# Differential attention, head norm and output projection in one stage, head norms of the projections without GpSimd, and modulation chunks moved into the feed-forward network

## The chip, the cores and the metric

The kernel runs on one core of a Trainium2 chip. The time is the device time of one execution in microseconds (us); the median of three runs of the kernel before is 2350.9 us (2348.88 to 2352.54). A core has TensorE (PE, matrix products into PSUM), VectorE (DVE), ScalarE (ACT), GpSimd (POOL) and a sync engine (SP) that only issues transfers here; each works through its own instructions in order, and semaphores tie them together.

## The reference, cut to what matters

A token sequence of 256 rows (S) with 1024 columns (D) goes through two transformer blocks, then a further block with a delta network and expert lookup that the change does not touch. Each of the first two blocks is:

```
mod = silu(c) @ ada_w[i] + ada_b[i]                  # 6 rows of 1024: the modulation
sh_a, sc_a, g_a, sh_f, sc_f, g_f = split(mod, 6)
h = rms_norm(x, attn_norm[i]) * (1 + sc_a) + sh_a
y = sparse_mixer(h, ...)  or  diff_mixer(h, ...)      # block 0 or block 1
x = x + g_a * y
h = rms_norm(x, ffn_norm[i]) * (1 + sc_f) + sh_f
x = x + g_f * swiglu(h, ...)                          # (silu(h @ w_gate) * (h @ w_up)) @ w_down
```

and the mixer of block 1, the differential attention, for 8 heads with two query-key pairs of 64 columns and values of 128:

```
q, k, v = split(h @ w_in, 3)                          # 1024 columns each
q, k = rope(rms_norm(q, q_norm)), rope(rms_norm(k, k_norm))    # by heads of 64
p = softmax(q @ k.T / 8, causal)                      # two maps per head
a = p[0] - lam * p[1]
o = rms_norm(a @ v, out_norm) * (1 - lam_init)        # by heads of 128
y = o @ w_out
```

## The kernel before, in words

The program is a chain of stages with a barrier behind each. Around the change they are, with their place in the profiled execution: proj0 (46 to 127), the projection of block 0 with head norm and rotation; turn0, its transposition; cmp (136 to 204), the compression of keys and values by a small network whose 4 MB of weights are `w1`; block 0's attention, output and feed-forward stages; norm1 (492 to 505); proj1 (505 to 591), the projection of block 1; turn1; diff (598 to 637), the differential attention; onorm1, its head norm; oturn1, a transposition; out1 (654 to 686), the output projection with the residual; fnorm1 (to 698) and ffn1 (698 to 891), the feed-forward network of block 1.

Products are made exact enough by splitting each operand into a rounded part (`_hi`, made by ACT) and a remainder (`_lo`, made by DVE) and multiplying three times. So every weight chunk takes a load by SP, a rounding on ACT and a subtraction on DVE before PE can use it.

A head norm in `project_heads` (from L752) goes so: DVE and ACT copy the product out of PSUM to `z` (L863, L903), ACT squares, DVE takes the mean, ACT the root, DVE the reciprocal; then GpSimd scales (L915), applies the gain (L919) and rotates (L928 to L933) in place.

The modulation of the next block needs a product of one row with 24 weight chunks of 1 MB ("ada", 128x8x256). This is done beside other stages by `Modulation` (from L130): SP loads a chunk into one of two buffers (L163), and DVE folds it into a row of 2048 columns by one multiply-add (L178). Chunks 0 to 7 of the third block's modulation are folded twice, into `main_mod` and `main_modc`. `load` of chunk number n (from the stage's first) waits until fold n−2 is done.

ffn1 (`swiglu`, from L1486) works in 22 tiles of 128 hidden columns. For tile i, PE computes gate and up (48 products with 256 columns, L1551 to L1553) from `u`, a weight piece of 1 MB, and later adds the down product (12 products with 512 columns) from `v`, 0.5 MB. u and v have rings of three buffers. ACT rounds u(i+2) and v(i+1) in tile i (L1586, L1592), DVE computes the coefficients of tile i (L1628 to L1634), the remainders of u(i+2) and v(i+1) (L1612, L1617), and then a fold (L178). SP issues, for each index i from 3, u(i) (once remainder i−3 is done), v(i), and an ada chunk. Before, ada number i−2 is issued at index i and fold number i−1 is done in tile i.

Of the kernel before, what the change touches and what calls it, by code (L numbers as in the profile page):

```python
# [15 lines left out]
P = 128  # L16
# [735 lines left out]
def project_heads(nc, k, name, chunks, heads, feed, z, ada):  # L752
# [4 lines left out]
    with Stage(nc, name) as st:  # L757
# [3 lines left out]
        most = max(n for _, n, _ in heads)  # L761
        known = []
        for _, _, gain in heads:
            if not any(gain is g for g in known):
                known.append(gain)
        h_hi, h_lo = k["h_hi"], k["h_lo"]
# [4 lines left out]
        rot = [st.sb(f"rot{i}", [P, TT, most, HALF]) for i in range(4)]  # L771
        psum = st.ps("psum", [P, 4, CW])
        w_hi_ready, w_split, product, taken, moved = (st.sem(n) for n in (
            "w_hi_ready", "w_split", "product", "taken", "moved"))
        gains_loaded, squared, mean_ready, root_ready, factor_ready, rotated, dve_done = (st.sem(n) for n in (
            "gains_loaded", "squared", "mean_ready", "root_ready", "factor_ready", "rotated", "dve_done"))
        scaled = st.sem("scaled")
        jobs = [(j, t) for j in range(len(chunks)) for t in range(TT)]
        block = st.block()

        def folds_at(j):
            of = len(chunks)
            return folds[j * len(folds) // of:(j + 1) * len(folds) // of]
# [11 lines left out]
        def roped(j):  # L795
            col, n, _ = heads[j]
            return z[:, :, col:col + n * HEAD]

        @block.sync
        def _(sp):  # L800
            for g, gain in enumerate(known):
                sp.dma_start(gains[:, g, :], gain.partition_broadcast(P)).then_inc(gains_loaded, 16)
            for j in range(len(chunks)):
                if j >= ring:
                    sp.wait_ge(w_split, PIECES + j - ring)
                    feed.load(sp, j)
                for chunk in folds_at(j):
                    beside.load(sp, chunk)
                if j == 0:
                    beside.load_bias(sp)  # L810

        @block.tensor
        def _(pe):
            for n, (j, t) in enumerate(jobs):
# [16 lines left out]
        def _(dve):  # L831
            def low_w(j):
# [5 lines left out]
            def mean(j):  # L838
                n = heads[j][1]
                dve.wait_ge(squared, j + 1)  # L840
                s = ss[:, j % 2, :, 0:n]
                if j >= 2:
                    dve.wait_ge(scaled, j - 1)
                dve.tensor_reduce(s, in_heads(sq[:, :, 0:n * HEAD], n), AX.X, ALU.add).then_inc(dve_done, 1)
                dve.wait_ge(dve_done, j + 1)
                dve.tensor_scalar(s, s, 1.0 / HEAD, EPS, ALU.mult, ALU.add).then_inc(mean_ready, 1)

            def factor(j):
                n = heads[j][1]
                s = ss[:, j % 2, :, 0:n]  # L850
                dve.wait_ge(root_ready, j + 1)
                dve.reciprocal(s, s).then_inc(factor_ready, 1)

            low_w(0)
            for j in range(len(chunks) + 1):
# [4 lines left out]
                if j < len(chunks):  # L860
                    col, width = chunks[j][1:]
                    dve.wait_ge(product, TT * j + 1)
                    dve.tensor_copy(z[:, 0, col:col + width], psum[:, TT * j % 4, 0:width]).then_inc(taken, 1)  # L863
                if 1 <= j <= len(heads):
                    factor(j - 1)
                if j < len(chunks):
                    for chunk in folds_at(j):
                        beside.fold(dve, chunk)

        @block.scalar  # L870
        def _(act):
# [7 lines left out]
            def square(j):  # L879
                n = heads[j][1]  # L880
                act.wait_ge(taken, j + 1)
                act.wait_ge(moved, j + 1)
                if j >= 1:
                    act.wait_ge(mean_ready, j)
                act.activation(sq[:, :, 0:n * HEAD], roped(j), ACT.Square).then_inc(squared, 1)

            def root(j):
                n = heads[j][1]
                act.wait_ge(mean_ready, j + 1)
                s = ss[:, j % 2, :, 0:n]  # L890
                act.activation(s, s, ACT.Sqrt).then_inc(root_ready, 1)

            high_w(0)
            for j in range(len(chunks) + 1):
                if j + 1 < len(chunks):
                    high_w(j + 1)
                if 1 <= j <= len(heads):
                    square(j - 1)
                    root(j - 1)
                if j < len(chunks):  # L900
                    col, width = chunks[j][1:]
                    act.wait_ge(product, TT * j + 2)
                    act.copy(z[:, 1, col:col + width], psum[:, (TT * j + 1) % 4, 0:width]).then_inc(moved, 1)  # L903

        @block.gpsimd
        def _(pool):
            step = InOrder(pool, rotated)
            beside.zero(pool)
            pool.wait_ge(gains_loaded, 16 * len(known))
            for j, (_, n, gain) in enumerate(heads):  # L910
                at = [g is gain for g in known].index(True)
                wide = [P, TT, n, HEAD]
                v = in_heads(roped(j), n)
                pool.wait_ge(factor_ready, j + 1)
                pool.tensor_tensor(v, v, ss[:, j % 2, :, 0:n].unsqueeze(3).broadcast_to(wide), ALU.mult  # L915
                                   ).then_inc(scaled, 1)
                pool.wait_ge(scaled, j + 1)
                for t in range(TT):
                    last = pool.tensor_tensor(v[:, t], v[:, t], gains[:, at, :].unsqueeze(1).broadcast_to([P, n, HEAD]),  # L919
                                              ALU.mult)  # L920
                    step(last)
                narrow = [P, TT, n, HALF]
# [2260 lines left out]
```

## Time and profile before

| | |
|---|---|
| median of 3 runs | 2350.9 us |
| profiled execution | 2355.41 us, its span 2353.0 us |
| mean granted PE clock | 0.925 |
| PE busy | 2045.8 us (87%) |
| DVE busy | 1638.3 us (70%) |
| ACT busy | 943.4 us (40%) |
| POOL busy | 231.3 us (10%) |

Times in the views count from the span's start. An instruction's row gives its start, its duration, engine, line, operation and names (out<-in); in brackets stands how long the engine was idle just before, and what ended that. The duration includes a little overlap with the next instruction, so from start to start is the pitch. "PEclk" is the granted clock as a share of 2.4 GHz.

### The profile page before, as it was taken

The numbers are of one execution on the slowest core, as the hardware profiler recorded it, in microseconds if no ns is written. First come the engines' busy times: TensorE is split into PE (matmuls) and PEld (weight loads), VectorE is DVE, ScalarE is ACT, GpSimd is POOL, SyncE is SP. The second block draws the span as 40 slices with busy tenths as digits, with TensorE's granted clock in tenths as the row PEclk, the third lists the DMA queues.
The fourth block names the chain that finished last, engine by engine and source line by source line (L and its number), as shares of the span: only waits on it lengthen the run. The fifth ranks groups of instructions, "written<-read, shape, count | busy, mean of one in ns | idle before, by whom it ended". The sixth has DMA issues, their size and how long they took to land. (4 is left out here: it accounts for less than half of the span.)

```text
span 2353.0 us, 41512 instructions
## 1 busy us (share of the span) xinstructions
PE 2045.8 (87%) x16568; PEld 1824.8 (78%) x16568; DVE 1638.3 (70%) x2708; ACT 943.4 (40%) x1393; POOL 231.3 (10%) x245
## 2 busy tenths in 40 slices
PE   8956799988569996988887979999778999999996
PEld 4955589968469995878776858999656778999996
DVE  3747778867778866774465662889996777666665
ACT  2304443333443333332343643444563334444443
POOL 1910000029000002420000300000000000000000
PEclk9956999999789998997898979999999999999998
DMA  8573488843148852320000034776005666555553
GB/s 279 210 181 108 148 306 317 303 163 126 40 163 310 306 214 92 113 86 19 2 4 3 10 127 155 227 228 220 24 0 181 213 223 221 191 183 193 180 196 134
DMA packets 163175, 376.42 MB, mean 160 GB/s; under 512 B 12586, under 2 KB 107562, under 8 KB 150954
## 3 DMA queue, kind: packets, MB, share of 16 engines
q1 hardware_dynamic: 153778, 365.50, 45.0%
q10 hardware_dynamic: 9218, 8.40, 1.0%
q8 instruction: 128, 2.10, 0.4%
q14 instruction: 51, 0.42, 0.1%
HBM read 362.85 MB, written 11.01 MB: 159 GB/s over the span
## 5 line engine op out<-in xcount | busy, mean ns | idle before, releaser
L1375 DVE TENSOR_TENSOR experts_v_lo<-experts_v,experts_v_hi 128x1024 fp32r<-128x1024 f32 x128 | 156.8, 1225 | 94.7 <-ACT experts_v_hi L1349 94.2
L1349 ACT CAST experts_v_hi<-experts_v 128x1024 fp32r<-128x1024 f32 x128 | 134.3, 1049 | 217.3 <-PE experts_py L1327 111.6
L1323 PE MATMUL experts_py<-experts_v_hi,experts_c_hi 128*128 128x512 f32 x512 | 204.1, 399 | 17.0 <-DVE experts_v_lo L1375 16.2
L1551 PE MATMUL ffn_pa<-all_h_hi,ffn_u_hi 128*128 128x256 f32 x704 | 199.0, 283 | 6.1 <-DVE ffn_u_lo L1612 6.1
L1324 PE MATMUL experts_py<-experts_v_lo,experts_c_hi 128*128 128x512 f32 x512 | 201.5, 394 | 0.0
L1552 PE MATMUL ffn_pa<-all_h_lo,ffn_u_hi 128*128 128x256 f32 x704 | 198.5, 282 | 0.0
L1553 PE MATMUL ffn_pa<-all_h_hi,ffn_u_lo 128*128 128x256 f32 x704 | 198.3, 282 | 0.0
L1327 PE MATMUL experts_py<-experts_v_hi,experts_c_lo 128*128 128x512 f32 x512 | 158.4, 391 | 0.0
L2965 PE MATMUL route_pa<-all_h_hi,route_u_hi 128*128 128x256 f32 x512 | 146.5, 286 | 8.8 <-DVE route_u_lo L2850 8.8
L1309 PE MATMUL experts_pa<-all_h_hi,experts_u_hi 128*128 128x256 f32 x512 | 144.7, 283 | 1.4 <-DVE experts_u_lo L1370 1.4
L2966 PE MATMUL route_pa<-all_h_lo,route_u_hi 128*128 128x256 f32 x512 | 145.8, 285 | 0.0
L2967 PE MATMUL route_pa<-all_h_hi,route_u_lo 128*128 128x256 f32 x512 | 145.8, 285 | 0.0
L1311 PE MATMUL experts_pa<-all_h_hi,experts_u_lo 128*128 128x256 f32 x512 | 144.9, 283 | 0.0
L1310 PE MATMUL experts_pa<-all_h_lo,experts_u_hi 128*128 128x256 f32 x512 | 144.9, 283 | 0.0
L1551 PEld LDWEIGHTS ffn_pa<-all_h_hi,ffn_u_hi 128*128 128x128 f32 x704 | 134.6, 191 | 8.4 <-DVE ffn_u_lo L1612 6.9
L1552 PEld LDWEIGHTS ffn_pa<-all_h_lo,ffn_u_hi 128*128 128x128 f32 x704 | 134.8, 191 | 1.6
L1553 PEld LDWEIGHTS ffn_pa<-all_h_hi,ffn_u_lo 128*128 128x128 f32 x704 | 134.6, 191 | 0.0
L1323 PEld LDWEIGHTS experts_py<-experts_v_hi,experts_c_hi 128*128 128x128 f32 x512 | 96.9, 189 | 47.8 <-issue 30.4
L1612 DVE TENSOR_TENSOR ffn_u_lo<-ffnw_u,ffn_u_hi 128x2048 fp32r<-128x2048 f32 (+1 forms) x50 | 101.3, 2035 | 44.4 <-ACT ffn_u_hi L1586 44.4
L825 PE MATMUL proj_psum<-proj_w_hi,all_h_hi 128*128 128x256 f32 (+1 forms) x384 | 112.5, 293 | 14.2 <-DVE proj_w_lo L835 14.2
L1327 PEld LDWEIGHTS experts_py<-experts_v_hi,experts_c_lo 128*128 128x128 f32 x512 | 96.6, 189 | 21.3
L826 PE MATMUL proj_psum<-proj_w_lo,all_h_hi 128*128 128x256 f32 (+1 forms) x384 | 111.5, 290 | 0.0
(582 smaller groups left out, 5885.2 us busy)
## 6 DMA issues: line engine op xcount, KB each, us to landing
experts_v<-in_peer_v SPq DMA_DIRECT2D x128, 512.0 KB, 3.4
ffnw_u<-in_ffn_columns SPq DMA_DIRECT2D x44, 1024.0 KB, 8.4
ffn_ada_w<-in_ada_w SPq DMA_DIRECT2D x38, 1024.0 KB, 5.6
route_u<-in_peer_u SPq DMA_DIRECT2D x64, 512.0 KB, 3.6
experts_u<-in_peer_u SPq DMA_DIRECT2D x64, 512.0 KB, 4.3
ffnw_v<-in_ffn_rows SPq DMA_DIRECT2D x44, 512.0 KB, 9.2
l1w_w<-in_diff_w_in SPq DMA_DIRECT2D x12, 1024.0 KB, 5.8
main_mod<-in_dn_w_qkv SPq DMA_DIRECT2D x24, 512.0 KB, 3.2
```

Of the source, the lines that this page charges most:

```text
L1310: pe.matmul(out, u_hi[:, b, cols], h_lo[:, c, :], start=False, stop=False)
L1311: last = pe.matmul(out, u_lo[:, b, cols], h_hi[:, c, :], start=False, stop=(c == KT - 1))
L1323: pe.matmul(py[:, 2 * t + n, :], c_hi[:, b, part], v_hi[:, b, cols], start=start, stop=False)
L1324: pe.matmul(py[:, 2 * t + n, :], c_hi[:, b, part], v_lo[:, b, cols], start=False, stop=False)
L1327: last = pe.matmul(py[:, 2 * t + n, :], c_lo[:, b, part], v_hi[:, b, cols], start=False, stop=stop)
L1375: dve.tensor_tensor(v_lo[:, i % 2, :], v[:, i % 2, :], v_hi[:, i % 2, :].bitcast(F32), ALU.subtract).then_inc(v_split, 1)
L1551: pe.matmul(out, u_hi[:, b, cols], h_hi[:, c, :], start=(c == 0), stop=False)
L1552: pe.matmul(out, u_hi[:, b, cols], h_lo[:, c, :], start=False, stop=False)
L1553: last = pe.matmul(out, u_lo[:, b, cols], h_hi[:, c, :], start=False, stop=(c == KT - 1))
L2965: pe.matmul(out, u_hi[:, b, cols], h_hi[:, c, :], start=(c == 0), stop=False)
L2966: pe.matmul(out, u_hi[:, b, cols], h_lo[:, c, :], start=False, stop=False)
L2967: last = pe.matmul(out, u_lo[:, b, cols], h_hi[:, c, :], start=False, stop=(c == KT - 1))
```

## The change

1. `project_heads` (both projections): ACT squares out of PSUM and then copies each head of 64 columns out of PSUM to `z` with the norm's factor as its scale (`place`); DVE applies gain and rotation to a whole group of two chunks at once (`rotate`). Eight PSUM banks are used instead of four. GpSimd only clears the modulation rows. The folds stand at given slots: in proj0 six at slots 0, 1, 2, 9, 10, 11; in proj1 only chunks 0 and 1, at slots 8 and 9 (before, four chunks).
2. Three small loads that cmp needs (`cmp_pos` twice, `cmp_w2`) move from the start of cmp to turn0, ahead of the four loads of `w1`.
3. The differential attention, its head norm, the output projection and the residual are one stage, "diff". Per head: the attention output stays in PSUM (`po`), ACT squares and scales it, GpSimd takes the power −1/2, PE transposes it, ACT and DVE split it, and PE multiplies it with the head's 128 rows of the output weights into four PSUM banks that gather over all heads (`acc`). `ps` and `pp` have one buffer instead of two. GpSimd makes the remainders of the weights. The stages onorm1, oturn1 and out1 are gone. Four of the modulation rows' sums are made here, four in fnorm1.
4. ffn1 now folds chunks 2 to 23 (22 chunks; before, 6 to 23). A new `lag` is 2 where the chunks fit with two tiles to spare, else 0; in ffn1 it is 0, in ffn0 (20 chunks) 2.

```diff
@@ swiglu
+    lag = 2 if chunks + 2 <= tiles else 0
@@ sync
-                if 2 <= i < chunks + 2:
-                    beside.load(sp, first + i - 2)
+                if lag <= i < chunks + lag:
+                    beside.load(sp, first + i - lag)
@@ vector
-                if 1 <= i < chunks + 1:
-                    beside.fold(dve, first + i - 1)
+                if lag // 2 <= i < chunks + lag // 2:
+                    beside.fold(dve, first + i - lag // 2)
@@ project_heads
-                if n >= 4:
-                    pe.wait_ge(taken if t == 0 else moved, j - 1)
-                bank = psum[:, n % 4, 0:width]
+                if n >= banks:
+                    pe.wait_ge(placed, j - banks // TT + 1)
+                bank = psum[:, n % banks, 0:width]
+            def rotate(j):
+                ...
+                step(dve.tensor_tensor(v, v, gains[:, at, :].unsqueeze(1).unsqueeze(1).broadcast_to([P, TT, n, HEAD]),
+                                       ALU.mult))
+                ...
+                for r, (a, b) in enumerate(((t1, cos), (t2, sin), (t2, cos), (t1, sin))):
+                    dve.tensor_tensor(turned[r], a, b, ALU.mult).then_inc(rotated, 1)
+                ...
+                dve.tensor_tensor(t1, turned[0], turned[1], ALU.subtract).then_inc(rotated, 1)
+                dve.tensor_tensor(t2, turned[2], turned[3], ALU.add).then_inc(rotated, 1)
+            def place(j):
+                ...
+                        last = act.activation(z[:, t, col + h * HEAD:col + (h + 1) * HEAD], in_banks(j)[:, t, cols],
+                                              ACT.Copy, scale=ss[:, j % 2, t, h:h + 1])
-        @block.gpsimd
-        def _(pool):
-            step = InOrder(pool, rotated)
-            beside.zero(pool)
-            pool.wait_ge(gains_loaded, 16 * len(known))
-            ...
@@ diff_attention, tensor
+            def values(h):
+                pe.wait_ge(pt_ready, h + 1)
+                if h >= 1:
+                    pe.wait_ge(o_split, h)
+            def turn_out(h):
+                pe.wait_ge(o_scaled, h + 1)
+                for t in range(TT):
+                    last = pe.transpose(po[:, 1, t * P:(t + 1) * P], o[:, t, :], k["ident"][:])
+            def multiply(h):
+                pe.wait_ge(o_split, h + 1)
+                pe.wait_ge(w_split, h + 1)
+                ...
+            for h in range(HEADS + 4):
+                if h + 1 < HEADS:
+                    scores(h + 1)
+                if 1 <= h <= HEADS:
+                    turn_probs(h - 1)
+                if 3 <= h <= HEADS + 2:
+                    turn_out(h - 3)
+                if h >= 4:
+                    multiply(h - 4)
+                if 2 <= h <= HEADS + 1:
                     values(h - 2)
@@ gpsimd
+            for h in range(HEADS):
+                factor(h)
+                low_w(h)
@@ vector
+            for h in range(HEADS + 3):
+                if 3 <= h:
+                    mean(h - 3)
                 if h < HEADS:
                     mask(h)
-                if h >= 1:
+                if 1 <= h <= HEADS:
                     combine(h - 1)
+                if 3 <= h:
+                    low_out(h - 3)
@@ scalar
+            for h in range(HEADS + 3):
+                if 3 <= h:
+                    square(h - 3)
                 if h < HEADS:
                     exp(h)
+                if 3 <= h:
+                    scale(h - 3)
                 if 1 <= h <= HEADS:
                     move_probs(h - 1)
-                if h >= 2:
-                    store(h - 2)
+                if 3 <= h:
+                    high_out(h - 3)
+                    high_w(h - 3)
@@ diff_layer
-                project_heads(nc, k, "proj1", chunks, heads, feed, z, (*ada, 0, 4))
+                project_heads(nc, k, "proj1", chunks, groups, feed, z, (*ada, 0, 2), (8, 9))
...
-            diff_attention(nc, k, ins, z, zt, o)
-            head_norm(nc, k, "onorm1", o[:], ins["diff_out_norm"], 1.0 - DIFF_LAM_INIT, row=(mod, range(4, 12)),
-                      feeds=(feed_out,))
-            turn(nc, k, "oturn1", o, [i * P for i in range(KT)], h_t)
-        project(nc, k, "out1", h_t, chunks_out, feed_out, residual=(x, m[2]), ada=(*ada, 4, 6))
-    feed_forward(nc, k, ins, 1, m, next_mod[:, 2 * D:3 * D], (*ada, 6, 24),
+            diff_attention(nc, k, ins, z, zt, mod, m[2], ins["diff_w_out"])
+    feed_forward(nc, k, ins, 1, m, next_mod[:, 2 * D:3 * D], (*ada, 2, 24), row=(mod, 6),
```

The queue of SP at the start of ffn1, before. The semaphores are reused from stage to stage and keep old names: the wait of u is on u's remainder, that of v on v's, that of the ada chunk on a fold.

```order
L157 DMA main_mod<-in_ada_b 1x2048 [waits attn_dve_done] x2
L163 DMA ffn_ada_w<-in_ada_w 128x8x256
L217 DMA ffnw_u<-in_ffn_columns 128x2048 [waits cmp_p_half]
L217 DMA ffnw_v<-in_ffn_rows 128x1024 [waits attn_scored]
L163 DMA ffn_ada_w<-in_ada_w 128x8x256
L1529 DMA main_mod<-in_norm_g 128x1024
L217 DMA ffnw_u<-in_ffn_columns 128x2048 [waits cmp_p_half]
L217 DMA ffnw_v<-in_ffn_rows 128x1024 [waits attn_scored]
L163 DMA ffn_ada_w<-in_ada_w 128x8x256 [waits out0_ada_bias_loaded]
L217 DMA ffnw_u<-in_ffn_columns 128x2048 [waits cmp_p_half]
```

The same place after:

```order
L163 DMA ffn_ada_w<-in_ada_w 128x8x256 x2
L157 DMA main_mod<-in_ada_b 1x2048 [waits attn_pt_ready] x2
L163 DMA ffn_ada_w<-in_ada_w 128x8x256 [waits l0b_w1_loaded0]
L217 DMA ffnw_u<-in_ffn_columns 128x2048 [waits cmp_gate_e]
L217 DMA ffnw_v<-in_ffn_rows 128x1024 [waits cmp_p_turned]
L163 DMA ffn_ada_w<-in_ada_w 128x8x256 [waits l0b_w1_loaded0]
L1546 DMA main_mod<-in_norm_g 128x1024
L217 DMA ffnw_u<-in_ffn_columns 128x2048 [waits cmp_gate_e]
L217 DMA ffnw_v<-in_ffn_rows 128x1024 [waits cmp_p_turned]
```

Two more ada chunks stand ahead of the first u of the queue, and the first that waits for a fold now stands ahead of u(3); before, it stood behind u(4).

DVE in ffn1 from the first tile's end of splitting, before (L1628 to L1634 are the coefficients of a tile, L1612 and L1617 the remainders of u and v):

```order
L1612 TENSOR_TENSOR ffn_u_lo<-ffnw_u,ffn_u_hi 128x2048 [waits cmp_p_turned]
L1617 TENSOR_TENSOR ffn_v_lo<-ffnw_v,ffn_v_hi 128x1024 [waits cmp_dve_done]
L1628 TENSOR_TENSOR ffn_coef<-ffn_act_out,ffn_pa 128x256 [waits attn_turned,attn_neg_max]
L1632 CAST ffn_c_hi<-ffn_coef 128x256 [waits attn_exped]
L1634 TENSOR_TENSOR ffn_c_lo<-ffn_coef,ffn_c_hi 128x256 [waits attn_probs]
```

And after:

```order
L1629 TENSOR_TENSOR ffn_u_lo<-ffnw_u,ffn_u_hi 128x2048 [waits cmp_exped]
L1634 TENSOR_TENSOR ffn_v_lo<-ffnw_v,ffn_v_hi 128x1024 [waits cmp_p_ready]
L178 SCALAR_TENSOR_TENSOR main_mod<-ffn_ada_w,main_silu_c,main_mod 128x2048 [waits attn_stored]
L178 SCALAR_TENSOR_TENSOR main_modc<-ffn_ada_w,main_silu_c,main_modc 128x2048
L1645 TENSOR_TENSOR ffn_coef<-ffn_act_out,ffn_pa 128x256 [waits attn_neg_max,cmp_dve_done]
L1649 CAST ffn_c_hi<-ffn_coef 128x256 [waits attn_scored]
```

The fold of the first chunk has moved a tile forward, to the end of tile 0.

PE in the diff stage, one head of the eight, before (scores L1742, transposed probabilities L1751, values L1760 to L1762):

```order
L1742 MATMUL diff_ps<-l1b_zt 128x128 [waits open_mean_ready]
L1742 MATMUL diff_ps<-l1b_zt 128x128
L1742 MATMUL diff_ps<-l1b_zt 128x256 x2
L1751 MATMUL diff_pp<-all_ident,diff_sc 128x128 [waits open_copied,open_turned]
L1751 MATMUL diff_pp<-all_ident,diff_sc 128x128 x2
L1760 MATMUL diff_po<-l1b_z,diff_pt 128x128 [waits open_copied]
L1761 MATMUL diff_po<-l1b_z,diff_pt 128x128
L1762 MATMUL diff_po<-l1b_z,diff_pt 128x128
```

One round of the loop after: the transposition of the output of head h−3 (L1810) and the twelve products of head h−4 (L1824 to L1828, the middle left out) stand ahead of the values of head h−2.

```order
L1793 MATMUL diff_pp<-all_ident,diff_sc 128x128 [waits open_copied,open_turned]
L1793 MATMUL diff_pp<-all_ident,diff_sc 128x128 x2
L1810 MATMUL diff_po<-all_ident,diff_o 128x128 [waits proj0_taken]
L1810 MATMUL diff_po<-all_ident,diff_o 128x128
L1824 MATMUL diff_acc<-diff_w_hi,all_h_hi 128x512 [waits proj0_summed,proj0_gains_loaded]
L1825 MATMUL diff_acc<-diff_w_lo,all_h_hi 128x512
...
L1828 MATMUL diff_acc<-diff_w_hi,all_h_lo 128x512 x2
L1802 MATMUL diff_po<-l1b_z,diff_pt 128x128 [waits proj0_gains_loaded,open_copied]
L1803 MATMUL diff_po<-l1b_z,diff_pt 128x128
L1804 MATMUL diff_po<-l1b_z,diff_pt 128x128
```

The values thus come behind two waits of other heads and 12 products.

## Rows read from the trace of the kernel before

**Rows 1.** Windows: start:end, length, busy per engine, clock, DMA share, GB/s.
```profile
core 0: us, PE busy (x) PEld busy (x) DVE busy (x) ACT busy (x) POOL busy (x), PEclk, DMA share, GB/s
598.00:638.00 40.00, 23.46 (x137) 18.42 (x138) 29.39 (x79) 22.79 (x83) 0.00 (x0) 0.70 0.02 4
698.00:892.00 194.00, 186.75 (x1321) 175.66 (x1322) 149.28 (x141) 73.20 (x71) 3.55 (x2) 0.98 0.71 258
```

**Rows 2.** Timeline of SP's issues in ffn1: start, duration.
```profile
732.69 0.38 SPq L163 DMA_DIRECT2D ffn_ada_w<-in_ada_w  x1
733.12 0.58 SPq L217 DMA_DIRECT2D ffnw_u<-in_ffn_columns  x1
```

**Rows 3.** Timeline of ACT in the same tiles.
```profile
730.20 0.39 ACT L1601 ACTIVATE ffn_act_out<-ffn_pa 128x256 f32<-128x256 f32 x1 [4.49 <-PE ffn_pa L1553]
...
738.54 0.39 ACT L1601 ACTIVATE ffn_act_out<-ffn_pa 128x256 f32<-128x256 f32 x1 [4.23 <-PE ffn_pa L1553]
740.48 1.91 ACT L1586 CAST ffn_u_hi<-ffnw_u 128x2048 fp32r<-128x2048 f32 x1 [1.55 <-DMA ffnw_u<-in_ffn_columns]
```

**Rows 4.** Timeline of DVE from fnorm1's end to ffn1's end.
```profile
697.10 0.69 DVE L517 TENSOR_TENSOR all_h_lo<-fnorm_psum,all_h_hi 128x512 fp32r<-128x512 f32 x1 [0.62 <-ACT all_h_hi L498]
...
712.34 1.22 DVE L1617 TENSOR_TENSOR ffn_v_lo<-ffnw_v,ffn_v_hi 128x1024 fp32r<-128x1024 f32 x1
...
732.59 0.41 DVE L1628 TENSOR_TENSOR ffn_coef<-ffn_act_out,ffn_pa 128x256 f32<-128x256 f32 x1
...
742.43 2.29 DVE L1612 TENSOR_TENSOR ffn_u_lo<-ffnw_u,ffn_u_hi 128x2048 fp32r<-128x2048 f32 x1 [1.92 <-ACT ffn_u_hi L1586]
744.64 1.22 DVE L1617 TENSOR_TENSOR ffn_v_lo<-ffnw_v,ffn_v_hi 128x1024 fp32r<-128x1024 f32 x1
745.77 2.35 DVE L178 SCALAR_TENSOR_TENSOR main_mod<-ffn_ada_w,main_silu_c,main_mod 128x2048 f32<-128x2048 f32 x1
748.04 0.41 DVE L1628 TENSOR_TENSOR ffn_coef<-ffn_act_out,ffn_pa 128x256 f32<-128x256 f32 x1
...
890.61 0.69 DVE L1649 TENSOR_TENSOR main_x<-main_x,ffnw_v 128x512 f32<-128x512 f32 x1
```

**Rows 5.** The tile ffnw_u in 698 to 892: waits for it (us, times) and landings.
```profile
  DMA ffnw_u<-in_ffn_columns: 31.0, 16
...
DMA to landing us min/median/max: 7.3/8.7/11.9
```

**Rows 6.** Timeline of PE: narrow products at half clock (ffn1) and at full (proj0).
```profile
700.08 0.41 PE L1553 MATMUL ffn_pa<-all_h_hi,ffn_u_lo 128*128 128x256 f32 x1
...
703.28 0.41 PE L1553 MATMUL ffn_pa<-all_h_hi,ffn_u_lo 128*128 128x256 f32 x1
...
109.80 0.28 PE L827 MATMUL proj_psum<-proj_w_hi,all_h_lo 128*128 128x256 f32 x1
...
112.61 0.28 PE L827 MATMUL proj_psum<-proj_w_hi,all_h_lo 128*128 128x256 f32 x1
```

**Rows 7.** DMA issues of the page: count, KB each, median us to landing.
```profile
ffn_ada_w<-in_ada_w SPq DMA_DIRECT2D x38, 1024.0 KB, 5.6
```

**Rows 8.** Timeline of POOL in proj0 and at proj1's end.
```profile
107.33 2.97 POOL L915 TENSOR_TENSOR l0b_z<-l0b_z,proj_ss 128x512 f32<-128x512 f32 x1
...
115.99 1.04 POOL L915 TENSOR_TENSOR l0b_z<-l0b_z,proj_ss 128x512 f32<-128x512 f32 x1
...
590.80 0.32 POOL L933 TENSOR_TENSOR l1b_z<-proj_rot 128x64 f32<-128x64 f32 x1
```

**Rows 9.** Waits in proj1 (506 to 592): total us, times, longest.
```profile
PE proj_psum L825 <- DVE proj_w_lo L835: 9.5, 4, 3.0
```

**Rows 10.** Waits in cmp (136 to 204).
```profile
DVE cmp_tok_t L1057 <- DMA cmp_w<-in_cmp_w: 14.1, 1, 14.1
DVE main_mod L178 <- DMA cmp_ada_w<-in_ada_w: 10.0, 5, 3.5
```

**Rows 11.** Timelines of DVE and ACT in diff: a mask, and the end of its exponentials.
```profile
624.48 0.95 DVE L1791 SCALAR_TENSOR_TENSOR diff_sc<-diff_ps,main_causal 128x768 f32<-128x768 f32 x1
...
627.81 0.19 ACT L1828 ACTIVATION_READ_ACCUMULATOR diff_sc<-diff_sc,diff_nm 128x1 f32 x1
```

**Rows 12.** Timeline of DVE in norm1, where a row sum is waited for.
```profile
496.38 0.69 DVE L530 SCALAR_TENSOR_TENSOR norm_gs<-norm_sum_psum,main_mod 128x512 f32<-128x512 f32 x1 [0.83 <-PE norm_sum_psum L195]
```

More of the change, by code:

```diff
@@ L749, in _, with project_heads @@
                     act.copy(out[:, t, col:col + width], psum[:, n % 4, 0:width]).then_inc(moved, 1)
-def project_heads(nc, k, name, chunks, heads, feed, z, ada):
+def project_heads(nc, k, name, chunks, groups, feed, z, ada, fold_slots):
     with Stage(nc, name) as st:
@@ L760, in project_heads @@
         ring = feed.ring
-        most = max(n for _, n, _ in heads)
         known = []
-        for _, _, gain in heads:
+        for _, _, _, gain in groups:
             if not any(gain is g for g in known):
                 known.append(gain)
+        heads = [n // span for _, span, n, _ in groups for _ in range(span)]
+        ends, at = {}, -1
+        for group in groups:
+            at += group[1]
+            ends[at] = group
+        most = max(heads)
+        widest = max(n for _, _, n, _ in groups)
         h_hi, h_lo = k["h_hi"], k["h_lo"]
@@ L806, in _ @@
                     feed.load(sp, j)
-                for chunk in folds_at(j):
-                    beside.load(sp, chunk)
+                for chunk, slot in zip(folds, fold_slots):
+                    if slot == j:
+                        beside.load(sp, chunk)
                 if j == 0:
                     beside.load_bias(sp)
+        @block.gpsimd
+        def _(pool):
+            beside.zero(pool)
         @block.tensor
@@ L831, in _ @@
         def _(dve):
+            step = InOrder(dve, rotated)
             def low_w(j):
@@ L854, in _ @@
             low_w(0)
-            for j in range(len(chunks) + 1):
+            for j in range(len(chunks) + 2):
                 if j + 1 < len(chunks):
@@ L859, in _ @@
                     mean(j - 1)
-                if j < len(chunks):
+                if j - 2 in ends:
+                    rotate(j - 2)
+                if 1 <= j <= len(heads):
+                    factor(j - 1)
+                if len(heads) <= j < len(chunks):
                     col, width = chunks[j][1:]
                     dve.wait_ge(product, TT * j + 1)
[L863 to L867, printed above, removed]
+                    dve.tensor_copy(z[:, 0, col:col + width], in_banks(j)[:, 0, 0:width]).then_inc(taken, 1)
+                for chunk, slot in zip(folds, fold_slots):
+                    if slot == j:
                         beside.fold(dve, chunk)
@@ L1765, in _ @@
             scores(0)
-            for h in range(HEADS + 2):
+            for n, j in enumerate(gate_jobs):
+                pe.matmul(acc[:, n, :], k["ones"][:], row[:, j * CW:(j + 1) * CW], start=True,
+                          stop=True).then_inc(row_summed, 1)
+            for h in range(HEADS + 4):
                 if h + 1 < HEADS:
@@ L1822, in _ @@
             act.activation(lam[:], lam[:], ACT.Exp).then_inc(lam_exp, 1)
+            for n, j in enumerate(gate_jobs):
+                act.wait_ge(row_summed, n + 1)
+                act.copy(row[:, j * CW:(j + 1) * CW], acc[:, n, :]).then_inc(row_moved, 1)
             def exp(h):
```

290 lines of the change are left out of this document (184 added, 106 removed).

## The prediction

> **What bounds the kernel now.** I read the windows by stage first [rows 1]: of the stages that the change touches, the feed-forward network of the differential layer (698 to 892, called ffn1 here) is by far the longest, with TensorE (PE) busy 186.8 of 194 us at a granted clock of 0.98: it is PE that bounds it. The differential attention (598 to 638) is not: PE is busy 23.5 of its 40 us, VectorE (DVE) 29.4, ScalarE (ACT) 22.8; they hand small pieces to each other. Then I read, inside ffn1, the queue that issues the loads (SP), ACT and DVE side by side [rows 2 to 4]. A tile is one 128-wide slice of the hidden layer; ACT's first operation on it starts 8.34 us after that of the tile before (730.20, 738.54) [rows 3]. Yet ACT, before it rounds the next tile's u, waits for that load: 31.0 us in 16 waits over the stage, and a u takes 7.3 us at least and 8.7 in the middle from issue to landing [rows 5]. So the loads are late already, and only because they are issued two tiles ahead does that not reach PE. That is the cover to watch.
>
> **ffn1: the loads lose a tile of their lead.** SP works in order; for each index it issues u, v and one chunk of the modulation weights ("ada"), and an ada waits until the fold two chunks back is done on DVE. Before, at index i it issues ada number i−2 and DVE does fold number i−1 in tile i. So the ada ahead of u(j), issued at index j−1, is number j−3; it waits for fold j−5, done in tile j−4. DVE needs u(j) in tile j−2: two tiles from one to the other. Now there are 22 chunks (2 to 23) for 22 tiles, so `lag` is 0: at index i ada number i, in tile i fold number i. The ada ahead of u(j) is number j−1, waits for fold j−3, and that is done in tile j−3. DVE needs u(j) in tile j−2, ahead of that tile's own fold. Fold, ada, u, rounding by ACT, remainder on DVE, next fold: a closed ring with one turn per tile.
>
> One turn, link by link, at the trace's own times. A fold ends at 732.59, when DVE starts on the next tile [rows 4]; SP issues ada at 732.69 and u at 733.12 [rows 2], 0.53 us. That u lands as ACT starts on it at 740.48 [rows 3]: 7.36. ACT to the start of low_u 742.43: 1.95. low_u to low_v 2.21, low_v to fold 1.13, fold to the next operation 2.27 [rows 4]. Sum 0.53+7.36+1.95+2.21+1.13+2.27 = 15.45 us, against 8.34 of PE. DVE's other three operations (1.1 us) and PE's work fall into the 7.36 us of waiting. Chunks 2 to 7 fold into two vectors (2.26 us more), so such a turn is 17.7.
>
> Turns: u(3) to u(21) are issued behind folds 0 to 18, 19 turns, which end with folds 1 to 19; five of these (chunks 3 to 7) are double: 5×17.7+14×15.45 = 304.8. Ahead of them the first double fold starts when low_v(1) is done at 713.5 [rows 4] and ends at 718.1, 20.3 us into the stage. Behind them I estimate 15.5: the last 48 narrow matmuls (5.7, less 3.4 already passed), the coefficient 1.2, 12 wide ones 2.7, four output pieces 5.3, and some 3.5 for a clock that will have fallen. Stage: 340.6, before 193.4 (the last remainder of the norm ends at 697.8, the last sum of the stage at 891.3 [rows 4]), **+147**. A PE that is busy 8.34 in 15.45 will lose clock; at the half clock of the stage's start 15 narrow matmuls take 3.20 us, at the full one 24 take 2.81 [rows 6], 0.213 and 0.117 each; with 48 narrow ones a tile and the 12 wide ones (8.34−48×0.117 = 2.7) stretched alike, a tile at half clock takes 10.2+4.9 = 15.1, just within a turn, so the clock costs nothing more. Bounds: landings of 8.7 throughout give 19×1.34 = +25 more; 5.6 us, the median of all ada loads [rows 7], gives 19×1.76 = −33.
>
> The Trainium skill, "DMA: Bandwidth & Descriptors", section "Queues, rings and completion order", says that each DMA engine consumes the descriptors of one queue in ring order. By it u's bytes can't pass the ada's issued 0.4 us ahead, as in the measured 7.36, and the sum stands; if they could, the lower bound would hold.
>
> The folds' own cost on DVE is small: a double-fold tile takes DVE 9.0 (its other work, 742.43 to 745.77 and three small ones of 1.1, 4.5 in all, and twice 2.27) against PE's 8.34, for six tiles instead of two: under 3 us, hidden in the turns.
>
> **Projections.** Before, GpSimd (POOL) scales and rotates the heads, and its last piece ends at 591.12 [rows 8], and of its 6.5 us chain on the last chunk I count 4 as tail, the rest beside DVE's and ACT's last copies; PE stood still 9.5 us in four waits for weights' remainders [rows 9], as DVE had double folds of 4.6 in four chunks. After, DVE and ACT do it; only two of the four folds stay, at the last slots. Taken away: POOL's tail, −4, and of the waits about 8 with their clock loss (−4 for the clock); added: about 6 of waits for DVE in the tail (a double fold 4.6, a remainder 2.2, a group's rotation some 2.9, by 1.13 us per 128x1024 operation [rows 4] and six small ones, against 48×0.117 = 5.6 of PE per chunk) and 4 after the last chunk. ACT gets a square and eight copies per chunk, with its rounding some 4.3 us, below 5.6. Net **−6**, bounds −12 and 0. In the sibling (46 to 128) one wait of 2.3 goes and POOL's tail shrinks, an early one comes: **−2.5**, bounds −8 and +1.
>
> **Compression.** DVE waits 14.1 us for small weights queued behind the large ones [rows 10]; these now go first. But folds follow each other at the landing of their chunks there (10.0 us of waits in 5) and PE's 128 matmuls end with them; I count **−2.5**, bounds −8 and 0.
>
> **Differential stage.** Before: 88.1 us, to the end of the projection's last sum (686.3), for attention, head norm, turn and projection with two double folds of 9.4 us of DVE. After, one stage. A head is no longer a short period on DVE but a chain through all engines. From mask(h) DVE and ACT take 3.5 us (624.48 to 628.00) to the end of exp(h) [rows 11], and ACT scales head h−3 only behind it; then scaling 0.6, turning 0.5 on PE, and PE's order puts the 12 wide multiplications of head h−4 (2.7, as above) ahead of the values of h−2 (0.65), whose square (0.8) and mean (0.2) the next mask waits for. Sum about 9.1; with hand-overs and half a clock on the PE parts 13. The granted clock in the stage was 0.70 before [rows 1]; I take 10.5. The first four masks have no multiplication: about 28 us to the fifth, then four periods, then about 26 for the last three heads and four output pieces: 28+42+26 = 96, **+8**. Bounds +2 (9.1) and +18 (13). Four of its row sums move to the next norm, one wait of 0.83 and a multiplication of 0.69 [rows 12]: **+1.5**, bounds 0 and +3.
>
> A rule speaks against this stage: the Trainium skill, "Trainium Architecture — The Big Picture", section "What this means for kernel authors", has VectorE and GpSimd share a port as an exclusive lock. The trace agrees that they meet: the same POOL operation takes 1.04 us alone and 2.97 beside DVE [rows 8]. Were DVE held for the eight w remainders of 128x1024 that POOL now makes (twice 1.04 each), that would be up to 2.1 per period, 8 for four; it lies within the bound of 18.
>
> **Sum.** −2.5−2.5−6+8+1.5+147 = +145.5 on the profiled execution's 2355.4, so 2501; the median of the runs is 4.5 lower (2350.9), which gives **2497 us**.
>
> **Rivals.**
> A: slow landings. The 7.36 is near the least (7.3); the median is 8.7 [rows 5]. For it: every load of the stage runs beside v and ada. Against it: the larger landings come where three loads are outstanding, and in the ring SP stands still between turns. Time: 2497+25 = 2522.
> B: quick landings. With the queue empty between turns, 1 MB of ada and 1 MB of u might come in 5.6 as an ada alone does. Against it: none of the stage's 19 came under 7.3 [rows 5]. Time: 2497−33 = 2464.
> C: not slower. The ring does not close, because fold and ada of one tile slide past each other and u(j) is in place when tile j−2 asks for it. Then ffn1 stays at 8.34 per tile, +3 for the double folds, and the rest decides: −2.5−2.5−6+8+1.5+3 = +1.5, or 2352; with the differential stage at its lower bound 2346. It would decide if a landing took less than 7.36−(15.45−8.34) = 0.3 us, or if SP issued u ahead of the ada; the program's order says neither.
> D: the ring closes and the differential stage also runs at half clock with the port held: P of 13, +10, so 2507, inside the range.
>
> **Numbers.** Forecast (with D) 78%, A 12%, B 7%, C 3%. This measurement can tell 0.2%, about 4.7 us. C splits evenly: faster 0.015, same 0.015, slower 0.97. The range goes from beyond the quick landing's half-way (2470) to beyond A (2532), with the small terms' bounds in it.
>
> **What would show it.** In ffn1: about 341 us, SP issuing each ada, u and v right behind a fold, ACT waiting some 7 us per tile for u, about 130 to 140 us in all, one tile per 15.4 us (17.7 in the first five), PE idle nearly half or at a low clock. In the projections no GpSimd work but memsets, and the next stage about 6 us earlier than 591.6−506. In the compression no 14 us wait. In the differential stage masks some 10 us apart from the fifth on. I am wrong if u's issue is not behind the fold of the tile before, if tiles follow at 8 to 10 us, or if the landing shrinks below 6.

## The result and the profile after

The changed kernel takes 2500.8 us (four runs, 2500.44 to 2508.84) against 2351.7 before: a ratio of 1.0645, with an interval of 1.0625 to 1.0665. The forecast was 2497. The profiled execution has a span of 2507.1 us, 154.1 more than before; it was the longest of the four (2508.84), the others took 2500.4 to 2501.0. By the first product or the last sum of each stage, those 154.1 are:

| stretch | before | after | difference | forecast |
|---|---|---|---|---|
| to the first product of turn0 (proj0) | 127.6 | 128.9 | +1.3 | −2.5 |
| turn0 | 8.7 | 10.2 | +1.5 | 0 |
| cmp | 68.4 | 65.0 | −3.4 | −2.5 |
| block 0 from its attention, to norm1's first transposition | 295.7 | 297.4 | +1.7 | 0 |
| proj1, to turn1 | 91.2 | 84.1 | −7.1 | −6 |
| turn1 | 6.7 | 4.6 | −2.1 | 0 |
| diff to the residual's last sum | 88.0 | 94.5 | +6.5 | +8 |
| fnorm1 | 11.5 | 12.8 | +1.3 | +1.5 |
| ffn1 | 193.5 | 344.6 | +151.1 | +147 |
| the rest of the program, unchanged | 1461.7 | 1465.0 | +3.3 | 0 |

The loss is ffn1. The table's small rows are smaller than what two traces of the same instructions differ by: the unchanged rest took 1455.9 us in e1's trace and 1450.0 in e6's.

Windows after, beside [rows 1]: the first is a part of the differential stage, the second ffn1. In ffn1 PE's busy time is spread over 344 us, the clock is down from 0.98 to 0.83, and no engine is full.

```profile
core 0: us, PE busy (x) PEld busy (x) DVE busy (x) ACT busy (x) POOL busy (x), PEclk, DMA share, GB/s
617.00:658.00 41.00, 26.67 (x116) 21.22 (x116) 16.82 (x44) 18.75 (x65) 12.79 (x9) 0.78 0.16 52
698.00:1042.00 344.00, 228.88 (x1320) 210.97 (x1320) 167.32 (x149) 70.30 (x70) 3.55 (x2) 0.83 0.44 156
```

Where no engine is full, one looks for a ring: a closed chain of waits that goes through several engines and comes back to its start. SP's issues of two neighbouring tiles, to set beside [rows 2]:

```profile
841.12 0.38 SPq L163 DMA_DIRECT2D ffn_ada_w<-in_ada_w  x1
841.54 0.58 SPq L217 DMA_DIRECT2D ffnw_u<-in_ffn_columns  x1
842.17 0.43 SPq L217 DMA_DIRECT2D ffnw_v<-in_ffn_rows  x1
856.49 0.38 SPq L163 DMA_DIRECT2D ffn_ada_w<-in_ada_w  x1
```

DVE in the same turn (columns as in [rows 4]):

```profile
838.75 2.35 DVE L178 SCALAR_TENSOR_TENSOR main_mod<-ffn_ada_w,main_silu_c,main_mod 128x2048 f32<-128x2048 f32 x1
841.01 0.41 DVE L1645 TENSOR_TENSOR ffn_coef<-ffn_act_out,ffn_pa 128x256 f32<-128x256 f32 x1
...
850.77 2.29 DVE L1629 TENSOR_TENSOR ffn_u_lo<-ffnw_u,ffn_u_hi 128x2048 fp32r<-128x2048 f32 x1 [8.56 <-ACT ffn_u_hi L1603]
852.98 1.22 DVE L1634 TENSOR_TENSOR ffn_v_lo<-ffnw_v,ffn_v_hi 128x1024 fp32r<-128x1024 f32 x1
854.12 2.34 DVE L178 SCALAR_TENSOR_TENSOR main_mod<-ffn_ada_w,main_silu_c,main_mod 128x2048 f32<-128x2048 f32 x1
856.38 0.41 DVE L1645 TENSOR_TENSOR ffn_coef<-ffn_act_out,ffn_pa 128x256 f32<-128x256 f32 x1
```

And ACT:

```profile
848.84 1.90 ACT L1603 CAST ffn_u_hi<-ffnw_u 128x2048 fp32r<-128x2048 f32 x1 [12.24 <-DMA ffnw_u<-in_ffn_columns]
```

The fold ends at 841.01, the ada goes out 0.11 later, u 0.42 behind it, ACT has it at 848.84 (7.30 us), DVE at 850.77, the next fold ends at 856.38: 15.37 us, for which 15.45 was forecast. What to see is that SP issues right behind a fold each time, so that nothing is ever ahead. The tile of u over the stage, beside [rows 5]: the wait has grown from 31.0 us to 250.2, and every one of the 19 loads is waited for.

```profile
L217 SPq DMA_DIRECT2D ffnw_u<-in_ffn_columns x19: 328/579/582, 717.3 to 1011.3; - x19
...
  DMA ffnw_u<-in_ffn_columns: 250.2, 19
...
DMA to landing us min/median/max: 7.3/7.3/8.8
```

Elsewhere: in cmp DVE's 14.1 us wait for the small weights is gone, but its waits for ada chunks went from 10.0 [rows 10] to 21.0:

```profile
DVE main_mod L178 <- DMA cmp_ada_w<-in_ada_w: 21.0, 7, 10.9
```

In proj0, where one wait was to go, a new one came. ACT waits for the fourth weight chunk, and PE's waits for the weights' remainders grow, here before and after:

```profile
68.29 1.90 ACT L910 CAST proj_w_hi<-l0w_w 128x2048 fp32r<-128x2048 f32 x1 [5.46 <-DMA l0w_w<-in_sp_w_in]
```

```profile
PE proj_psum L825 <- DVE proj_w_lo L835: 4.8, 2, 3.0
```

```profile
PE proj_psum L833 <- DVE proj_w_lo L845: 9.1, 3, 4.6
```

Two neighbouring masks of the differential stage stand 10.5 us apart:

```profile
617.40 0.94 DVE L1889 SCALAR_TENSOR_TENSOR diff_sc<-diff_ps,main_causal 128x768 f32<-128x768 f32 x1
...
627.86 0.96 DVE L1889 SCALAR_TENSOR_TENSOR diff_sc<-diff_ps,main_causal 128x768 f32<-128x768 f32 x1
```

### The profile page after: what moved, and what is told of

Its sections match the earlier page's. It is cut to its first block and busy times, and to the rows that moved or that the text cites. A ratio compares the mean times of both kernels' runs of the same rounds, so it can differ in the third digit from the quotient of the medians.

```text
span 2507.1 us, 41343 instructions
## 1 busy us (share of the span) xinstructions
PE 2093.0 (83%) x16472; PEld 1857.1 (74%) x16472; DVE 1626.9 (65%) x2750; ACT 967.5 (39%) x1541; POOL 126.2 (5%) x109
## 5 line engine op out<-in xcount | busy, mean ns | idle before, releaser
L1568 PE MATMUL ffn_pa<-all_h_hi,ffn_u_hi 128*128 128x256 f32 x704 | 219.8, 312 | 114.7 <-DVE ffn_u_lo L1629 114.7
L1568 PEld LDWEIGHTS ffn_pa<-all_h_hi,ffn_u_hi 128*128 128x128 f32 x704 | 153.3, 218 | 124.0 <-DVE ffn_u_lo L1629 123.2
L1334 PE MATMUL experts_py<-experts_v_hi,experts_c_hi 128*128 128x512 f32 x512 | 204.2, 399 | 18.9 <-DVE experts_v_lo L1386 18.2
L1569 PE MATMUL ffn_pa<-all_h_lo,ffn_u_hi 128*128 128x256 f32 x704 | 215.5, 306 | 0.0
L1570 PE MATMUL ffn_pa<-all_h_hi,ffn_u_lo 128*128 128x256 f32 x704 | 214.9, 305 | 0.0
L1603 ACT CAST ffn_u_hi<-ffnw_u 128x2048 fp32r<-128x2048 f32 (+1 forms) x50 | 84.0, 1695 | 252.5 <-DMA ffnw_u<-in_ffn_columns 250.2
L1569 PEld LDWEIGHTS ffn_pa<-all_h_lo,ffn_u_hi 128*128 128x128 f32 x704 | 153.4, 218 | 0.8
L1570 PEld LDWEIGHTS ffn_pa<-all_h_hi,ffn_u_lo 128*128 128x128 f32 x704 | 152.2, 216 | 0.0
```

What stands on the lines that cost most here:

```text
L1334: pe.matmul(py[:, 2 * t + n, :], c_hi[:, b, part], v_hi[:, b, cols], start=start, stop=False)
L1568: pe.matmul(out, u_hi[:, b, cols], h_hi[:, c, :], start=(c == 0), stop=False)
L1569: pe.matmul(out, u_hi[:, b, cols], h_lo[:, c, :], start=False, stop=False)
L1570: last = pe.matmul(out, u_lo[:, b, cols], h_hi[:, c, :], start=False, stop=(c == KT - 1))
```

## The experiments

Each kernel is compared with the kernel before on the same chip. There were ten runs, of nine kernels, and none of them leaves out any part of the computation.

**The order of ffn1 alone, mended.** e1 is the changed kernel with this edit:

```diff
     lag = 2 if chunks + 2 <= tiles else 0
+    behind = max(lag, 1)
 ...
-            for i in range(tiles):
-                if i >= ring:
+            for i in range(max(tiles, chunks + behind)):
+                if ring <= i < tiles:
 ...
-                if lag <= i < chunks + lag:
-                    beside.load(sp, first + i - lag)
+                if behind <= i < chunks + behind:
+                    beside.load(sp, first + i - behind)
```

> The changed kernel, with one edit in ffn1: SP issues ada number i-1 at index i (it was number i), and DVE still folds number i in tile i. The ada ahead of u(j) is then number j-2 and waits for the fold of tile j-4, two tiles ahead of u's use. Theory (the ring of fold, ada, u, rounding, remainder, fold, one turn per tile): the ring opens, ffn1 falls from 344.6 to about 197 us and the time to about 2353. Rival 1 (the four more chunks, six double folds instead of two, load DVE until it bounds the stage): the folds are all still there, ffn1 stays above 300. Rival 2 (the differential stage or the projections hold part of the loss): the time stays above 2365.

Measured: 2351.5 us, ratio 1.0008 (0.9997 to 1.002). ffn1 is 197.5 us (695.2 to 892.8). The same 22 chunks are folded, six of them twice, and DVE is busy 167.2 us here and 167.3 in the changed kernel; PE is full again at 0.99:

```profile
695.00:893.00 198.00, 187.68 (x1320) 174.45 (x1320) 167.24 (x150) 71.87 (x70) 3.55 (x2) 0.99 0.76 273
```

So the 147 us are the order of one queue, and what the whole rest of the change does to the time is nothing that can be told from zero. Both rivals fall. ACT still waits 89.2 us for u over this stage, and PE only 3.9 us for u's remainders (111.6 in the changed kernel): a wait of ACT is not by itself a loss.

**The order alone, put into the kernel before.** e2 is the kernel before with

```diff
+    lag = 0 if chunks == 18 else 2
 ...
-                if 2 <= i < chunks + 2:
-                    beside.load(sp, first + i - 2)
+                if lag <= i < chunks + lag:
+                    beside.load(sp, first + i - lag)
 ...
-                if 1 <= i < chunks + 1:
-                    beside.fold(dve, first + i - 1)
+                if lag // 2 <= i < chunks + lag // 2:
+                    beside.fold(dve, first + i - lag // 2)
```

> The kernel before, with the order of ffn1 alone changed: ada number i is issued at index i and folded in tile i (before: number i-2 and number i-1), still 18 chunks of which two fold twice. Theory (the ring): u(3) to u(18) stand behind an ada that waits for the fold of the tile before; 16 turns, one of them 17.7 us and 15 of 15.45, after them five tiles at PE's pace: ffn1 about 309 us instead of 193.4, time about 2466. Rival (the chunks added to the stage and the double folds make the loss): the time stays at 2351.

Measured: 2470.7 us, ratio 1.0518 (1.0492 to 1.0545), against 2466 forecast. Two neighbouring folds start at 842.97 and 858.37, 15.40 apart:

```profile
842.97 2.35 DVE L178 SCALAR_TENSOR_TENSOR main_mod<-ffn_ada_w,main_silu_c,main_mod 128x2048 f32<-128x2048 f32 x1
...
858.37 2.35 DVE L178 SCALAR_TENSOR_TENSOR main_mod<-ffn_ada_w,main_silu_c,main_mod 128x2048 f32<-128x2048 f32 x1
```

The ring needs neither the added chunks nor the new stage: it costs 121 us without them. The stage itself is 316.5 us where 309 was expected; three of its turns took 16.7 to 17.8 us.

**What a turn is made of.** e6 is the changed kernel, whose ring stays closed, with SP's order turned round:

```diff
                 if i >= ring:
+                    if lag == 0:
+                        sp.wait_ge(beside.folded, i - 2)
                     sp.wait_ge(u_split, PIECES + i - ring)
                     feed_u.load(sp, i)
                     ...
-                if lag <= i < chunks + lag:
-                    beside.load(sp, first + i - lag)
+                if lag == 0 and 1 <= i:
+                    beside.load(sp, first + i - 1)
+                if lag and lag <= i < chunks + lag:
+                    beside.load(sp, first + i - lag)
 ...
+            if lag == 0:
+                beside.load(sp, first + tiles - 1)
```

> The changed kernel; in ffn1 SP waits for the same fold as there, but then issues u and v ahead of the ada chunk instead of behind it. The ring stays closed with one turn per tile. Theory (u's 7.3 us from issue to landing hold the 1 MB of ada ahead of it): u lands in 5 to 5.6 us, and the ada's 0.43 us of issue leaves the ring too: a turn of about 13, time about 2455. Rival (7.3 us is what such a load takes, whatever is queued ahead): only the 0.43 go, time about 2492.

Measured: 2434.7 us, ratio 1.0365 (1.0338 to 1.0392). A turn, from SP's issue of u to the next:

```profile
790.77 0.33 SPq L217 DMA_DIRECT2D ffnw_u<-in_ffn_columns  x1
791.14 0.44 SPq L217 DMA_DIRECT2D ffnw_v<-in_ffn_rows  x1
791.62 0.43 SPq L163 DMA_DIRECT2D ffn_ada_w<-in_ada_w  x1
803.27 0.33 SPq L217 DMA_DIRECT2D ffnw_u<-in_ffn_columns  x1
```

The landings of u in the stage:

```profile
DMA to landing us min/median/max: 4.7/4.8/5.4
```

12.5 us a turn instead of 15.4: 2.5 for the landing (7.3 to 4.8, and the ada's own median goes from 5.3 to 8.2) and 0.43 for the ada's issue. The theory's way is confirmed, its size not (a turn of 13 and 2455 us were expected): both it and the lower bound of the forecast (5.6, [rows 7]) took too much for the load with nothing ahead of it. The 7.3 us that looked like a least landing [rows 5] were a u with 1 MB queued ahead of it.

**The differential stage.** e4 is e1 with two lines of PE's loop exchanged, so that the values of head h−2 come ahead of the products of head h−4:

```diff
-                if h >= 4:
-                    multiply(h - 4)
                 if 2 <= h <= HEADS + 1:
                     values(h - 2)
+                if h >= 4:
+                    multiply(h - 4)
```

> As e1_ada_behind, and in the diff stage PE does the values of head h-2 ahead of the twelve products of head h-4. Theory (the products, 3.9 us in the changed kernel's trace, stand in the chain that sets the head's period of 10.4 us): the period falls by 3.9 less about 1.2 of new waiting for the split of the output, to about 7.7, and the time by some 10 to 13 against e1. Rival (the chain is closed by DVE and ACT, and PE's products only fill a wait for the split of the output): the period stays at 10 and the time within 3 of e1.

Measured: 2344.2 us, ratio 0.9973 (0.9961 to 0.9984); e1, beside it, 2351.5. The masks of heads 4 to 7, in e1 and then in e4 (start, duration):

```profile
613.49 0.94 DVE L1890 SCALAR_TENSOR_TENSOR diff_sc<-diff_ps,main_causal 128x768 f32<-128x768 f32 x1
624.76 0.96 DVE L1890 SCALAR_TENSOR_TENSOR diff_sc<-diff_ps,main_causal 128x768 f32<-128x768 f32 x1
635.55 0.96 DVE L1890 SCALAR_TENSOR_TENSOR diff_sc<-diff_ps,main_causal 128x768 f32<-128x768 f32 x1
645.89 0.96 DVE L1890 SCALAR_TENSOR_TENSOR diff_sc<-diff_ps,main_causal 128x768 f32<-128x768 f32 x1
```

```profile
614.57 0.94 DVE L1890 SCALAR_TENSOR_TENSOR diff_sc<-diff_ps,main_causal 128x768 f32<-128x768 f32 x1
623.48 0.94 DVE L1890 SCALAR_TENSOR_TENSOR diff_sc<-diff_ps,main_causal 128x768 f32<-128x768 f32 x1
632.03 0.94 DVE L1890 SCALAR_TENSOR_TENSOR diff_sc<-diff_ps,main_causal 128x768 f32<-128x768 f32 x1
640.54 0.95 DVE L1890 SCALAR_TENSOR_TENSOR diff_sc<-diff_ps,main_causal 128x768 f32<-128x768 f32 x1
```

The period falls from 10.8 to 8.7, not to 7.7, and the time by 7.4 us, not 10 to 13. The products were in the chain, but something new holds the mask. DVE and POOL in e4 show it: the mean of 0.17 us takes 1.16 beside POOL's subtraction and ends as that ends (632.12 and 632.10), and the mask waits behind it.

```profile
630.96 1.16 DVE L1915 TENSOR_SCALAR diff_ss<-diff_ss 128x2 f32<-128x2 f32 x1 [1.75 <-ACT diff_o L1967]
```

```profile
629.70 2.40 POOL L1864 TENSOR_TENSOR diff_w_lo<-diff_w,diff_w_hi 128x1024 fp32r<-128x1024 f32 x1 [5.36 <-ACT diff_w_hi L1988]
```

e5 adds to e4 that ACT calls `scale(h - 3)` ahead of `exp(h)`.

> As e4_values_first, and ACT scales the output of head h-3 ahead of the exponentials of head h. Theory: the exponentials (with the mask 3.5 us) leave the chain of the output; period about 6 to 6.5, time 5 to 9 below e4. Rival: ACT now stands still for GpSimd's power (about 1.2 us from the mean to the factor) ahead of the exponentials, and the probabilities' own chain gets longer by as much: no change against e4, or slower by up to 5.

Measured: 2342.0 us, ratio 0.9967 (0.9952 to 0.9983), the masks 8.5 apart as in e4. The rival holds: ACT waits for POOL's power instead.

```profile
625.18 0.62 ACT L1974 ACTIVATE diff_o<-diff_po,diff_ss 128x128 f32<-128x128 f32 x2 [1.25 <-POOL diff_ss L1860]
```

e7 takes e4 (and the slots of the next experiment) and moves `low_w`, the remainders of the output weights, from GpSimd to DVE, behind `low_out`:

```diff
                 if 3 <= h:
                     low_out(h - 3)
+                    low_w(h - 3)
```

> As e4_values_first with the proj0 slots 1, 3, 5, 7, 9, 11, and in the diff stage VectorE instead of GpSimd makes the remainders of the output weights (eight of 128x1024, 1.2 us each), behind the split of the output. Theory (in e4's trace the mean of 0.17 us takes 1.16 where GpSimd's 2.4 us subtraction runs beside it, and so holds the next mask): the period falls from 8.5 to about 7.5, the time 4 to 6 below a kernel with GpSimd's subtraction (2333), about 2328. Rival (DVE's own 1.2 us come into the chain instead): the same or slower, 2333 to 2338.

Measured: 2328.0 us, ratio 0.9907 (0.9887 to 0.9927). The mean takes 0.17 us for every head again. The two last masks start at 626.05 and 633.62, 7.57 apart:

```profile
626.05 0.96 DVE L1884 SCALAR_TENSOR_TENSOR diff_sc<-diff_ps,main_causal 128x768 f32<-128x768 f32 x1
633.62 0.96 DVE L1884 SCALAR_TENSOR_TENSOR diff_sc<-diff_ps,main_causal 128x768 f32<-128x768 f32 x1
```

The two periods before these are 8.68. The gain rests on the masks: by its time e7 can't be told from e5b (below), the same slots with GpSimd's subtraction and e5's order of ACT, since the two intervals overlap. And part of the rival is there: DVE's subtraction (624.67, 1.23 us) ends only as the mean starts (625.97), and the mask follows without a gap.

e8 is e7 with e5's order of ACT.

> As e7_low_w_dve, with ACT's scaling of the output ahead of the exponentials. Theory (in e5 the scaling waited 1.25 us for GpSimd's power, itself late behind the held mean; with the port free the factor comes 1 us earlier): 2 to 5 below e7. Rival (the exponentials' delay costs what the scaling gains, as in e5): within 2 of e7.

Measured: 2328.8 us, ratio 0.9918 (0.9898 to 0.9938), the last masks again 7.56 apart: within 2 us of e7, so the scaling's place is worth nothing that can be told. Whether DVE's subtraction alone sets the 7.57 was not tried.

**The projection of block 0.** e5b is e5 with the six folds at slots (1, 3, 5, 7, 9, 11) instead of (0, 1, 2, 9, 10, 11).

> As e5_scale_first, and the six folds of proj0 stand at slots 1, 3, 5, 7, 9, 11 instead of 0, 1, 2, 9, 10, 11. Theory (the 4.6 us that PE waits in proj0 at about 65 us come from the same kind of ring: weights chunk 3 is queued behind an ada that waits for fold 0, which waits for its own landing): the wait goes, 3 to 4 us less than e5. Rival (the wait is one for bandwidth, 327 GB/s in 56 to 70): less than 1 us of difference.

Measured: 2333.3 us, ratio 0.9921 (0.9904 to 0.9939), 8.7 below e5 on the same chip. In the traces turn0's first product comes at 120.7 instead of 126.2, 5.5 us earlier, and the wait for the fourth weight chunk is gone. So proj0 has the ring in small: SP held that chunk behind an ada that waited for a fold. The remaining 3.2 of the 8.7 are not accounted for by these traces; each kernel's runs scatter by 4 to 10 us.

**The small loads of cmp.** e9 is e7 with the three small loads behind `w1` in turn0; e10 is e7 again, on the same chip.

> As e7_low_w_dve, but cmp's three small loads are issued behind the four w1 loads in turn0 instead of ahead of them. Theory (cmp is bounded by the landings of the ten ada chunks and not by the start of its products): DVE's wait of some 11 to 14 us for the small weights comes back, the products start that much later, and yet the stage is only 3 to 5 us longer, turn0 about 1 us shorter; time 2 to 4 above e10. Rival (the small loads' early start is worth its full wait): 10 or more above.

> The kernel of e7_low_w_dve once more, on the same chip as e9_small_last: about 2328, ratio to the kernel before 0.990 to 0.992.

Measured: 2330.5 us both; ratios 0.9927 (0.991 to 0.9943) and 0.9916 (0.9896 to 0.9936). DVE's wait for the small weights is back in e9, 7.6 us, and cmp with turn0 takes 77.0 us against 75.0 in e10 (first product of turn0 to that of the attention). The move of those loads is worth 2 us in the traces at most and nothing that the times can tell. The split was not the expected one: turn0, which was to be 1 us shorter, is 15.0 us in e9 and 10.3 in e10, and cmp 62.0 and 64.7. cmp's first product comes 0.4 to 0.7 us after SP has issued turn0's last load in both (132.26 and 132.7, 130.17 and 130.9), so SP's issues set the end of turn0.

## Why the prediction was right, step by step

- **The ring in ffn1** (forecast 340.6 us, measured 344.6). First fold done 19.2 us into the stage (20.3), tail 15.4 (15.5), and 19 turns of 310.0 together (304.8): single turns 15.4, most double ones 17.7. The difference is a few longer turns (20.1, 18.9 and 16.7 us), where loads landed in up to 8.8 us (one with the load of a norm's gains ahead of it). e1 and e2 show it from both sides. That the clock adds nothing held: it fell to 0.83, and turns stayed at 15.4. The tail's stated parts add up to 15.0, not the 15.5 written.
- **The size of the waits** was misread: I forecast 130 to 140 us of ACT waiting for u, and it is 250.2. ACT has little else to do, so it waits 12.2 us per turn, most of the turn, and not only for the landing. DVE's 8.6 us idle per turn is nearer to it. It changed no term.
- **The bounds of the landing.** Rival A (8.7 throughout) didn't come: the median fell to 7.3. In the ring SP issues nothing for 14 us before each ada; in e1, where loads overlap again, the median is 8.5. That the overlap is the cause was not tried alone. Rival B's 5.6 didn't come either while the ada is ahead; e6 shows 4.8 for u ahead of it. The Trainium skill's rule ("DMA: Bandwidth & Descriptors", section "Queues, rings and completion order") that an engine consumes one queue's descriptors in ring order fits both numbers; it speaks of the order of consuming, not of when a write is finished, so that u can't pass the ada rests on the measured 7.3 and 4.8.
- **proj0** was sized wrongly: −2.5 forecast, +1.3 measured. But five traces with the same instructions up to there (the changed kernel, e1, e4, e5, e6) have turn0's first product at 125.8 to 128.9, against 127.6 and 127.0 in those with the old proj0 (the kernel before, e2), so the term lies between −1.8 and +1.9 and its sign is open. The step that failed is "an early one comes", which I took as smaller than what goes: PE's wait behind GpSimd's tail fell by 4.2 us (4.7 to 0.5), and its waits for remainders rose by 4.3 (4.8 to 9.1), where one of 2.3 was to go. e5b shows that it is the queue.
- **turn0, turn1.** +1.5 and −2.1 were not in the sum. turn1's transpositions take 273 ns instead of 421 in the middle. Before, PE stood still 4.5 us ahead of them until GpSimd's tail was done, and the granted clock in their first 4 us was 0.50 to 0.54; after, the gap is 0.6 us and the clock 1.00. turn0's +1.5 has three more issues in SP's queue: SP's issues in turn0 took 8.1 us before and 9.5 after, and each time their end came 0.7 us ahead of cmp's first product; e9 lengthens turn0 by moving them.
- **cmp** −3.4 for −2.5: bounded by the ada chunks as forecast; the 11 us that PE starts earlier turned into waits for ada (21.0 us for 10.0).
- **proj1** −7.1 for −6 (−5.9 in e1), **fnorm1** +1.3 for +1.5: right in size.
- **diff** +6.5 for +8: masks 3 to 7 stood at 608.50, 617.40, 627.86, 638.22 and 648.53, so a period of 10.4 where 10.5 was taken, and the fifth mask 27.2 us in (28). The 10.5 was a choice between 9.1 and 13 and not worked out, so its closeness is partly luck; e1, with the same instructions in the stage, has 10.8. e4 shows that PE's products were in that chain. The port that GpSimd and VectorE share, weighed there as up to 2.1 per period, is real but small in the changed kernel (a mean of at most 0.40 us for 0.17) and becomes 1.0 once the products are out of the way; this agrees with the Trainium skill's exclusive lock ("Trainium Architecture — The Big Picture", section "What this means for kernel authors"), though a subtraction of 2.40 us held a far shorter time than itself, since the mean came late in it.
- **The total.** 2497 against 2500.8 is closer than the working was: the traces give +154.1 for the +145.5 of the sum, 4.1 of it in ffn1, 3.8 in proj0 and 3.3 in the unchanged rest, which scatters by more than that. What the forecast had right is the ring; the last few us are luck.

## What to carry to other kernels

When work is added "beside" a stage, look at what its loads' waits stand in front of in the issuing queue: a load that waits for a consumer makes every load behind it wait too, and how many tiles lie between the wait and the next use decides, not the load's cost. One index of difference moved one stage by 147 us while the arithmetic was the same. A ring shows as every engine partly idle, one constant period, and issues that follow a consumer's end at once; add its links from the trace, and here the stage was forecast to about 1%. And where a stage gets a new short chain, check what a pipelined loop puts between its links (here twelve products, then a shared port).

The kernel of e7 keeps the change, loads each ada one index later, exchanges values and products, gives the weights' remainders to VectorE and spreads proj0's folds: 2328 to 2330.5 us, 0.8 to 0.9% below the kernel before and 6.8 to 6.9% below the changed one.

## What the runs showed of the hardware

- A 1 MB load issued into an idle queue landed in 4.8 us (e6), one with another 1 MB queued 0.42 us ahead in 7.3 (the changed kernel): the megabyte ahead cost 2.5 us.
- A VectorE operation of 0.17 us took 1.16 beside a GpSimd subtraction of 2.40 and ended with it (e4); with that subtraction on VectorE it took 0.17 again (e7).
- The granted clock was 0.83 over ffn1 with PE busy two thirds of the time, 0.99 with PE full (e1). Where PE had waited 4.5 us ahead of turn1, its transpositions there took 421 ns in the middle; in the changed kernel, with a gap of 0.6 us, 273. In turn0 the shorter wait (0.5 us for 4.7) changed nothing, 421 in both: there the clock was at 0.50 from 124 us on, at the end of proj0, although PE was busy throughout.
